# Activation tables loaded ahead, a sigmoid gate without reciprocals and two late projections in a hybrid attention and mixture-of-experts layer

## The edit

In the mixing, the sigmoid of the forgetting heads' output gate is no longer taken as each quarter leaves PSUM. The quarters are copied, and one tanh over all of them follows behind the logarithm of the forget gate, with the exponential's table loaded for it; the factor 1/2 goes into the values, and the `+1` into the product on VectorE. Ahead of the group norm the table with both logarithm and exponential is loaded, so that the norms of the routing find both. In the routing, the second block's transposed half is copied ahead of its root. The per-layer projection, four products of 128x512, is cut in two halves of columns: the first half's two products stay in the routing behind the first selection's rank, the second half's weights are fetched during the experts and its two products are made in the last item and behind the last scatter. In the tail the gate is ScalarE's Sigmoid, its table loaded after the second root; the reciprocals are gone, the last gate product no longer waits for a PSUM bank, the norm's factors for both blocks are made together at the end, and the output leaves in four stores instead of three.

```diff
-        wproj = hT[:, :, :].rearrange("p a b -> p (a b)").rearrange("p (k n) -> p k n", k=2)
+        gate, junk = ring[:, 3, 0:2 * D], ring[:, 4, :]
+        wproj0 = hT[:, :, :].rearrange("p a b -> p (a b)")[:, 0:2 * PW].rearrange("p (k n) -> p k n", k=2)
+        wproj1 = LZ[:, :, :].rearrange("p a b -> p (a b)"), lora[:, 0:PW]
...
-            sp.dma_start(wproj.rearrange("p k n -> p (k n)"), t["wproj"]).then_inc(s_ple, 16)
+            sp.dma_start(wproj0.rearrange("p k n -> p (k n)"), t["wproj"][0]).then_inc(s_ple, 16)
...
                 expert_piece(2, q)
+                if q == 0:
+                    for k in range(2):
+                        sp.dma_start(wproj1[k], t["wproj"][1, :, k * PW:(k + 1) * PW]).then_inc(s_ple1, 16)
...
-            sp.wait_ge(s_tdve, tdve_at["out0"])
-            sp.dma_start(out[:, 0, :], xs[:, 0, :]).then_inc(s_out, 16)
-            sp.wait_ge(s_tact, tact_at["out2"])
-            sp.dma_start(out[:, 1, 0:PW], xs[:, 1, 0:PW]).then_inc(s_out, 16)
-            sp.wait_ge(s_tdve, tdve_at["out1"])
-            sp.dma_start(out[:, 1, PW:D], xs[:, 1, PW:D]).then_inc(s_out, 16)
-            sp.wait_ge(s_out, 16 * 3)
+            def store(b, q):
+                sp.dma_start(out[:, b, q * PW:(q + 1) * PW], xs[:, b, q * PW:(q + 1) * PW]).then_inc(s_out, 16)
+
+            sp.wait_ge(s_tact, tact_at["out10"])
+            store(1, 0)
+            sp.wait_ge(s_tdve, tdve_at["out11"])
+            store(1, 1)
+            sp.wait_ge(s_tact, tact_at["out01"])
+            store(0, 1)
+            sp.wait_ge(s_tdve, tdve_at["out00"])
+            store(0, 0)
+            sp.wait_ge(s_out, 16 * 4)
...
-            def project(g, ks=(0, 1)):
-
-                b, q = g // 2, g % 2
-                for k in ks:
-                    mm = pe.matmul(bank((2, 3, 0, 1)[g]), pTt[:, k, b * P:(b + 1) * P],
-                                   wproj[:, k, q * 512:(q + 1) * 512], start=(k == 0), stop=(k == 1))
-                if ks[-1] == 1:
-                    fin(mm, f"pp{g}")
-
-            pe.wait_ge(s_ple, 32)
-            project(0)
+            def project(b, k):
+
+                mm = pe.matmul(bank(2 + b), pTt[:, k, b * P:(b + 1) * P], wproj0[:, k, :], start=(k == 0), stop=(k == 1))
+                if k == 1:
+                    fin(mm, f"pp{2 * b}")
+
+            def project_late(b):
+                for k in range(2):
+                    mm = pe.matmul(bank(6 + b), pTt[:, k, b * P:(b + 1) * P], wproj1[k], start=(k == 0), stop=(k == 1))
+                if b == 1:
+                    finish(mm, "tpe", "pl1")
+
             pe.wait_ge(s_dve, dve_at["sel0"])
             pe.matmul(PS[:, 4, 0:NE], c_("tri"), R[:, 2, :], start=True, stop=True)
             pe.matmul(PS[:, 4, NE:2 * NE], c_("ones")[:, 0:P], R[:, 2, :], start=True, stop=False)
-            project(1)
+            pe.wait_ge(s_ple, 32)
+            project(0, 0)
+            project(0, 1)
             pe.wait_ge(s_dve, dve_at["sel1"])
             fin(pe.matmul(PS[:, 4, NE:2 * NE], c_("tri"), R[:, 3, :], start=False, stop=True), "rank")
-            project(2)
+            project(1, 0)
...
-                pe.wait_ge(s_act, act_at["pp3"])
+                pe.wait_ge(s_act, act_at["pp2"])
...
+                if last:
+                    pe.wait_ge(s_ple1, 32)
+                    project_late(0)
...
-            project(3, (0,))
+            project(1, 1)
             turn(1)
-            project(3, (1,))
...
             scatter_last()
+            project_late(1)
...
-            pe.wait_ge(s_tact, tact_at["gate3"])
             finish(gates(1, 1, range(KD), 256, 512), "tpe", "gate4")
...
-                    fin(act.activation(FG[:, n - 22, :], bank(n % 4, SEQ), ACT.Sigmoid), f"z{n}")
+                    fin(act.activation(FG[:, n - 22, :], bank(n % 4, SEQ), ACT.Copy), f"z{n}")
...
-                    fin(act.activation(FV[:, n - NZ - 1, :], bank(n % 4), ACT.Copy), f"z{n}")
+                    fin(act.activation(FV[:, n - NZ - 1, :], bank(n % 4), ACT.Copy, scale=0.5), f"z{n}")
...
                         fin(act.activation(tmp8[:, 1, :], tmp8[:, 1, :], ACT.Ln, bias=1.0), "ffl")
+                        act.preload_act_table_set("exp_and_others")
+                        act.wait_ge(s_act, act_at[f"z{NZ - 1}"])
+                        fin(act.activation(FG[:, :, :], FG[:, :, :], ACT.Tanh, scale=0.5), "fg")
...
+            act.preload_act_table_set("natural_log_exp_and_others")
             pe_done("var")
             fin(rsqrt(flat(1), two(6), epsc[:, 1:2]), "gsd")
...
+            turned(1, 1)
             rms(1)
-            turned(1, 1)
...
             projected(0)
+            act.wait_ge(s_act, act_at["pp0"])
+            gathered(1)
             projected(1)
-            act.wait_ge(s_act, act_at["pp1"])
-            gathered(1)
-            projected(2)
-            projected(3)
...
-            act.preload_act_table_set("natural_log_exp_and_others")
-            for b in range(TB):
+            def transposed(b):
                 act.wait_ge(s_tpe, tpe_at[f"t{b}1"])
                 for k in range(4, KD):
-                    ins = act.activation(hT[:, k, b * P:(b + 1) * P], PS[:, 5 + 2 * b, (k - 4) * P:(k - 3) * P], ACT.Copy,
+                    ins = act.activation(hT[:, k, b * P:(b + 1) * P], PS[:, 5, (k - 4) * P:(k - 3) * P], ACT.Copy,
                                          scale=p_("ple", k))
                 fin_t(ins, f"hT{b}1")
                 for q in range(2):
                     act.wait_ge(s_tdve, tdve_at[f"x3{b}{q}"])
-                    if (b, q) != (0, 0):
-                        act.wait_ge(s_tact, tact_at["sq00" if b == 0 else ("sq01" if q == 0 else "sq10")])
-                    square(f"sq{b}{q}", 2 * b + q, xs[:, b, q * PW:(q + 1) * PW], PW * q)
-                act.wait_ge(s_tdve, tdve_at[f"half{b}"])
-                act.wait_ge(s_tact, tact_at[f"sq{b}1"])
-                fin_t(inverse_root(col[:, 4 + b:5 + b], col[:, 2 * b + 1:2 * b + 2], col[:, 12 + b:13 + b]), f"rstd{b}")
-
-            CHUNKS = ((0, 0, 512), (0, 512, 1024), (1, 0, 512), (1, 512, 768), (1, 768, 1024))
-            for g, (b, c0, c1) in enumerate(CHUNKS):
-                q = c0 // PW
+                    square(f"sq{b}{q}", 2 * b + q, xs[:, b, q * PW:(q + 1) * PW], PW * (2 * b + q))
+
+            def root(name, dst, ss, bias):
+                fin_t(act.activation(dst, ss, ACT.Ln, bias=bias, scale=1.0 / D), f"ln{name}")
+                act.wait_ge(s_tact, tact_at[f"ln{name}"])
+                fin_t(act.activation(dst, dst, ACT.Exp, scale=-0.5), f"rstd{name}")
+
+            def gated(g, b, c0, c1, bank_, at):
                 act.wait_ge(s_tpe, tpe_at[f"gate{g}"])
-                act.wait_ge(s_tdve, tdve_at[f"neg{b}"])
-                fin_t(act.activation(gate[:, b * D + c0:b * D + c1], PS[:, 2 * q + b, c0 - q * PW:c1 - q * PW],
-                                     ACT.Exp, scale=col[:, 16 + b:17 + b]), f"gate{g}")
+                fin_t(act.activation(gate[:, b * D + c0:b * D + c1], PS[:, bank_, at:at + c1 - c0],
+                                     ACT.Sigmoid, scale=col[:, 4 + b:5 + b]), f"gate{g}")
+
+            def squared(g, b, c0, c1):
                 act.wait_ge(s_tdve, tdve_at[f"x4{g}"])
-                act.wait_ge(s_tact, tact_at[f"sq{g - 1}"] if g else tact_at["sq10"])
-                square(f"sq{g}", 20 + g, xs[:, b, c0:c1], 0)
-                if c1 == D:
-                    act.wait_ge(s_tdve, tdve_at[f"part{b}"])
-                    act.wait_ge(s_tact, tact_at[f"sq{g}"])
-                    fin_t(inverse_root(col[:, 14 + b:15 + b], col[:, 20 + g:21 + g], col[:, 18 + b:19 + b]), f"root{b}")
-            act.wait_ge(s_tdve, tdve_at["fin2"])
-            act.wait_ge(s_tact, tact_at["root1"])
-            fin_t(act.activation(xs[:, 1, 0:PW], xs[:, 1, 0:PW], ACT.Copy, scale=col[:, 15:16]), "out2")
+                square(f"sq{g}", 20 + g, xs[:, b, c0:c1], 4 * PW + (PW * g if g < 3 else 3 * PW))
+
+            transposed(0)
+            act.preload_act_table_set("natural_log_exp_and_others")
+            act.wait_ge(s_tdve, tdve_at["half0"])
+            act.wait_ge(s_tact, tact_at["sq01"])
+            root("0", col[:, 4:5], col[:, 1:2], col[:, 12:13])
+            transposed(1)
+            act.wait_ge(s_tdve, tdve_at["half1"])
+            act.wait_ge(s_tact, tact_at["sq11"])
+            root("1", col[:, 5:6], col[:, 3:4], col[:, 13:14])
+            act.preload_act_table_set("sigmoid_and_others")
+            act.wait_ge(s_tact, tact_at["rstd1"])
+            gated(0, 0, 0, 512, 0, 0)
+            squared(0, 0, 0, 512)
+            gated(1, 0, 512, 1024, 2, 0)
+            squared(1, 0, 512, 1024)
+            gated(2, 1, 0, 512, 1, 0)
+            squared(2, 1, 0, 512)
+            gated(3, 1, 512, 768, 3, 0)
+            squared(3, 1, 512, 768)
+            gated(4, 1, 768, 1024, 4, 0)
+            act.preload_act_table_set("natural_log_exp_and_others")
```

(80 more changed lines are left out.)

## What the kernel has to compute

```python
for i in range(DEPTH):                                   # DEPTH = 1
    h = rmsnorm(x, mix_norm[i])
    z = h @ w_in[i]
    ...
    fox_out = fox_attention(q, k, hd(fv), log_f).reshape(B, S, FOX_WIDTH) * jax.nn.sigmoid(fog)
    rwkv_out = rwkv7_time_mix(z_rwkv, ...)
    x = x + jnp.concatenate([fox_out, rwkv_out], axis=-1) @ w_out[i]
    x = x + moe_ffn(rmsnorm(x, moe_norm[i]), w_router[i], b_router[i], w_gu[i], b_gu[i], w_down[i], b_down[i])
    gate = jax.nn.sigmoid(rmsnorm(x, ple_norm[i]) @ w_ple_gate[i])
    x = x + gate * (p[i] @ w_ple_proj[i])
return rmsnorm(x, final_norm)
```

## Where the time went without the edit

| | |
|---|---|
| time, median of 3 runs (lowest to highest) | 1285.59 us (1284.89 to 1287.96) |
| the profiled execution's own time, and its span | 1289.38 us, 1287.6 us |
| TensorE busy | 1191.3 us (93%) |
| VectorE, ScalarE busy | 307.5 us (24%), 181.1 us (14%) |
| DMA, mean over the span | 338 GB/s, 434.97 MB |
| chain that ended last | DMA 46%, PE 46%, DVE 4%, ACT 2% |

### Its profile

One profiled execution on the slowest core, in us unless ns is written; L12 is line 12 of the kernel. 1 busy time (PEld: TensorE's weight loads), 2 busy tenths in 40 slices (PEclk: granted clock), 3 DMA queues, 4 the chain that ended last, 5 costly groups with the idle time before them and its releaser, 6 DMA issues.

```text
span 1287.6 us, 16763 instructions
## 1 busy us (share of the span) xinstructions
PE 1191.3 (93%) x6900; PEld 522.4 (41%) x6900; DVE 307.5 (24%) x631; ACT 181.1 (14%) x331; POOL 0.2 (0%) x4
## 2 busy tenths in 40 slices
PE   6999996899999999999999999999999999999994
PEld 5888765654333333333333323233333233223333
DVE  2444533333121212111111112111112111111136
ACT  2411422133000000000000000000100000000022
POOL 0000000000000000000000000000000000000000
PEclk9999996698999999999999999999999999999997
DMA  9631020165969999999999999999999999999940
GB/s 385 263 132 67 23 87 26 39 240 220 394 281 427 429 429 428 429 429 428 429 429 428 429 428 429 429 428 429 429 429 428 429 429 429 428 429 429 429 183 33
DMA packets 31793, 434.97 MB, mean 338 GB/s; under 512 B 3921, under 2 KB 4049, under 8 KB 5265
## 3 DMA queue, kind: packets, MB, share of 16 engines
q1 hardware_dynamic: 31760, 434.50, 80.3%
HBM read 433.44 MB, written 1.05 MB: 337 GB/s over the span
## 4 chain that ended last, share of the span: by engine, by line
DMA 46%; PE 46%; DVE 4%; ACT 2%; issue 1%; SPq 0%; DVEq 0%; ACTq 0%
DMA ring<-in_we 46%; PE PS L785 21%; PE PS L450 7%; PE PS L492 3%; PE PS L634 2%; PE PS L587 1%; PE PS L745 1%; PE PS L760 1%; PE PS L863 1%; DVE ring L1517 1%; PE PS L462 1%; PE PS L455 1%; PE PS L799 1%; PE PS L686 1%; PE PS L564 1%
## 5 line engine op out<-in xcount | busy, mean ns | idle before, releaser
L785 PE MATMUL PS<-ring,FV 128*64 128x512 f32 x3024 | 680.6, 597 | 42.6 <-DMA ring<-in_we 41.9
L785 PEld LDWEIGHTS PS<-ring,FV 128*64 128x64 f32 x3024 | 207.4, 137 | 483.1 <-issue 392.5
L450 PE MATMUL PS<-hT,ring 128*128 128x256 f32 x416 | 95.0, 387 | 0.8 <-ACT hT L917 0.8
L450 PEld LDWEIGHTS PS<-hT,ring 128*128 128x128 f32 x416 | 79.5, 193 | 13.1 <-ACT hT L917 1.2
L1387 DVE TENSOR_SCALAR rz<-con,lora 64x64 f32<-64x64 f32 x30 | 7.4, 246 | 303.6 <-PE PS L785 303.6
L1466 DVE TENSOR_SCALAR hT<-PS 128x512 f32<-128x512 f32 x32 | 22.1, 691 | 197.6 <-PE PS L785 197.6
L1144 DVE TENSOR_TENSOR FV<-PS,prm 128x512 f32<-128x512 f32 x32 | 22.1, 691 | 184.7 <-PE PS L752 184.7
L1071 ACT ACTIVATE FV<-PS 128x512 f32<-128x512 f32 x32 | 19.1, 597 | 310.1 <-PE PS L826 310.1
L745 PE MATMUL PS<-xq,rz 128*64 128x512 f32 x256 | 62.0, 605 | 0.0
L760 PE MATMUL PS<-B,rz 64*128 64x512 f32 x248 | 61.6, 615 | 0.0
L1069 ACT ACTIVATE hT<-hT 128x512 f32<-128x512 f32 x32 | 20.1, 630 | 267.0 <-DVE hT L1458 267.0
(11 more groups left out here) (255 smaller groups left out, 736.2 us busy)
## 6 DMA issues: line engine op xcount, KB each, us to landing
ring<-in_we SPq DMA_DIRECT2D x189, 2048.0 KB, 23.1
ring<-in_wz SPq DMA_DIRECT2D x7, 2048.0 KB, 21.6
B<-in_we SPq DMA_DIRECT2D x3, 2048.0 KB, 7.7
ring<-in_wo SPq DMA_DIRECT2D x2, 2048.0 KB, 7.9
ring<-in_wgate SPq DMA_DIRECT2D x2, 2048.0 KB, 24.3
con<-in_con SPq DMA_DIRECT2D x1, 1181.0 KB, 7.2
xq<-in_x SPq DMA_DIRECT2D x2, 512.0 KB, 4.6
ring<-in_wz SPq DMA_DIRECT2D x1, 1024.0 KB, 9.4
```

What stands on the lines that cost most here:

```text
L450: mm = pe.matmul(bank(n % 4, SEQ), w[:, k, at:at + P], hT[:, k, :], **flags)
L785: mm = pe.matmul(PS[64 * h:64 * h + 64, bank_, :], lhs(4 * (q % 2) + k), w[:, k, h, :], start=(first and k == 0), stop=(q % 2 == 1 and k = ...
```

## Timing with the edit

New time over old: 0.9892, so faster.

The changed kernel takes 1272.3 us (median of 4 runs, 1271.84 to 1277.93) against 1286.78 us before (median of 4, 1284.89 to 1288.40; the first three of them gave the 1285.59 us that the forecast started from): ratio 0.9892, 95% interval 0.9866 to 0.9919. The profiled execution took 1271.97 us with a span of 1270.2 us.

The account below looks back on a forecast made before the run. VectorE was taken to pace the tail, table loads and projections to delay routing, and TensorE's slots to hold back the weight stream. Tail -10.5, routing -5 and mixing +2.3 gave about -13 us: 1272.5 us, range 1268 to 1279.

Parts of the forecast that it names:

- The tail: Gates to the end: without reciprocals TensorE instead of VectorE sets the pace, end near 1277 instead of 1287.6, gain 10.5 us.
- about 8 us had been reckoned: Behind the last gate: sigmoid, product, square, hidden table load, roots and four stores take about 8 us more.
- The late projection behind the last scatter: Ahead of the gates: this projection delays their start by some 1.7 us.
- The routing: Ahead of the experts: without two table loads, copy first and one projection moved, the first item comes 5 us earlier.
- the projection at the lower clock: In the routing before: the first two projections, 3.76 us for one at the lower clock, delay the rank.
- That this gain reaches the end: Weight stream: DMA's queue waits for TensorE's slots at 365 to 370 us, so the stream starts earlier by as much.
- The moved weights of 0.5 MB: Weight stream: they fit into the gap where the DMA queue is empty, at 365 to 370 us.
- The mixing: Table load (1.28 us) and wide tanh (about 1 us) land ahead of ScalarE's copy: 2.3 us lost, perhaps more.
- the 0.18 us as time to spare: Mixing, at the ScalarE copy at 172.50 us: TensorE had only 0.18 us to spare.
- The way to a loss: Ahead of the gates TensorE's clock falls, doubling their 28 us: end near 1300 us; chance of slower 0.03.

## Afterwards

### Why the prediction was right

The forecast was 1272.5 us and the kernel takes 1272.3 us. The main cause is the tail, and in it the reciprocals on VectorE: with them alone put back the stretch from the first gate product to the end took 45.07 us instead of 36.53 us, 8.5 us more, and the kernel 1282.15 us, 9.85 us more. That is about 60 to 70% of the 14.5 us between the medians. The terms one by one:

**The tail, forecast as -10.5 us because TensorE instead of VectorE would set its pace: right, somewhat small.** From the last awaited weight to the end the profiled executions take 74.17 us before and 62.20 us after, 12.0 us less. Before, one chunk's exponential on ScalarE stood behind the square of the chunk before, which waited for add, reciprocal (3.35 us), product and sum on VectorE: 6.7 to 7.5 us a chunk, one after the other. So the pace was that of a loop through both engines, in which VectorE works about 5.2 us a chunk. After, the gate products run as one block to 1262.3 us; the end follows 7.9 us behind, where about 8 us had been reckoned. From the first gate product to the end 12.2 us are gained. The run with the reciprocals back gives 8.5 us of them up in its trace; the other 3.7 us, behind the absent wait for a bank, the last product's clock and the later norm, were not tested one by one. The late projection behind the last scatter cost what was forecast: 1.75 us between the scatter's start and the first gate product. Not forecast was that the other late projection, in a wait of the last item, spares the two products behind it the lower clock: they take 7.1 us with it, 8.55 us and 8.78 us in the executions without it. These 1.7 us are about what the forecast fell short by here.

**The routing, forecast as -5 us: the mechanism held, the size depends on the clock.** The two loads are gone and the second block's logits run without their wait of 1.97 us. The stretch from the projection's weights to the first expert slot's release fell from 24.04 us to 20.11 us in the changed kernel's profile, to 20.05 us in one other execution with this routing, and to 17.2 and 17.3 us in two more: 3.9 us at the lower clock, 6.8 us at the full one. The only trace of the kernel before has the clock down as well, so how much of the 6.8 us is the clock stays open. The forecast had named the projection at the lower clock as a cost of before; it stays a cost when the clock falls, since one projection still stands ahead of the rank. With tables and order of before alone put back the wait of 1.97 us returned and the kernel took 1275.22 us, 2.9 us more; but most of that difference lies ahead of the routing in the two traces, and the routing itself took only 0.4 us more than in the changed kernel's trace and 3.3 us more than in those at the full clock. The projection's move was not tested alone. Three more loads of 1.28 us went, one of the group norm and two of the first block's root, and that gained nothing: the stretch that holds them, from the fetch of the expert biases to the issue of the projection's weights, is 24.91 us before and 24.92 us after.

**That this gain reaches the end: right.** The weight stream begins when TensorE frees a slot and then takes a fixed time: from its start to the last awaited landing 840.9 us before, 840.8 us after, and 840.7 to 841.0 us in the four other executions. From the first slot's release to its start it is 58.0 us in all six. So an early microsecond counts in full although DMA limits 840 us in between. The moved weights of 0.5 MB cost nothing there.

**The mixing, forecast as a loss of 2.3 us: right in direction and at its place.** TensorE's wait for the copy grew from 0.18 us to 2.56 us. The forecast read the 0.18 us as time to spare; it was a wait, so nothing was to spare and the delay counts in full. With the sigmoid put back the wait was 0.18 us again, the way to the copy 2.4 us shorter, and the kernel took 1268.17 us, 4.1 us less. In its trace a higher granted clock behind the copy (0.83 against 0.76) gives more. Whether the tanh has a part in that clock stays open: with the tanh that stretch took from 91.7 to 94.3 us, against 89.5 us without it and 93.1 us before. This part of the change costs time.

So the sum stands on the right places, but that it met the time within 0.2 us is luck: the terms' errors, -1.5 us in the tail and +1.1 us in the routing of the profiled execution, nearly cancelled, and single runs of either kernel differ by several us (1271.84 to 1277.93 after; 1281.75 to 1290.14 in 17 later runs of the kernel before, whose median of 1285.52 us makes the gain 13.2 us instead of 14.5). The two profiled executions alone would have misled: their spans differ by 17.4 us, and by 168 us the changed kernel is 3.9 us ahead, almost all at the same instructions. Of four executions with the very same instructions up to there, two were as late as the kernel before.

The way to a loss, TensorE at the lower clock through the gates, didn't come: 1.00 was granted there.

```profile
1233.00:1241.00 8.00, 7.49 (x22) 3.49 (x21) 2.76 (x5) 4.14 (x11) 0.00 (x0) 1.00 0.01 3
1241.00:1262.00 21.00, 21.00 (x69) 12.41 (x67) 7.01 (x14) 9.24 (x23) 0.00 (x0) 1.00 0.00 0
```

The Trainium skill's page "ScalarE: Activation LUTs", section "Table sets: the hidden batching unit", names natural_log_exp_and_others as a set with both ln and exp, so that one load serves both. The trace agrees where that set was asked for, with no load between the root's two activations; where it was not, the kernel before loaded twice, 1.28 us each.

### What to carry to other kernels

In a tail that alternates between engines, follow one chunk around its loop: the longest operation in the loop is paid for every chunk, even if no engine of the loop is busy all the time, and taking it out can hand the pace to another engine, as here to TensorE. Before an operation is put into a waiting engine's stream, look at what stands behind it and whether its reader waits already: TensorE already waited 0.18 us for the copy, so a free-looking load and tanh ahead of it cost 2.4 us, while a projection put into a wait of TensorE's own made the way to the gates 1.35 us shorter. Time saved ahead of a long stretch that another resource limits is kept if that stretch starts earlier with the saving; compare its length in both traces before discounting the gain. And compare two traces at places where both programs have the same instructions before a difference is put down to the change: here 3.9 of 17.4 us could not be put down to it.

### What the runs showed of the hardware

The granted clock of TensorE fell in the routing without any idle time ahead of it in the profile: in the changed kernel TensorE was busy for all of 289.07 to 294.07 us, mostly with logit products of 32 columns, and the granted clock was 0.83 in the second half of that and 0.50, its lower level, after. In two other executions with the same instructions there (the reciprocals put back in one, the first late projection left out in the other), which were busy for 2.30 and 2.29 us of the 2.5 us in the same place, it stayed at 1.00. The same instructions of the routing thus take 17.2 or 20.1 us.

A table load costs ScalarE its 1.28 us and little else in the mixing of the changed kernel: the load begins at 168.72 us, 0.02 us behind the end of the logarithm, and the tanh starts at 170.01 us, 0.01 us behind the end of the load. The Trainium skill's page "ScalarE: Activation LUTs", section "What ACT_TABLE_LOAD costs", gives 1283 ns for the load, which the trace shows, and a drain of 1380 ns beside it, which it doesn't show.
